# Inputs laid out ahead of the launch, layer 0's keys kept on chip, and past taps summed on VectorE, in a two-layer hybrid decoder step on eight cores

### What does this kernel compute?

```python
D_MODEL = 1024; SEQ = 2048; MEM_LEN = 256; X_HEADS = 4; CONV_A_W = 31; POOL_WINDOWS = (2, 4, 8, 16); D_FF = 2816

def reference(...):
    p_mem_k = einsum('nmd,lde->lnme', mem_prompt, wk_x)      # both layers, also outputs
    p_mem_v = einsum('nmd,lde->lnme', mem_prompt, wv_x)
    prompt outputs = _trunk(x_prompt, p_mem_k, p_mem_v, zero histories, 0, W)
    sample outputs = _trunk(x_sample, cache_mem_k, cache_mem_v, state_convA, state_poolB, state_convD, PAST_LEN, W)

def _trunk(x, mem_k, mem_v, hist_a, hist_b, hist_d, pos0, W):
    # layer 0
    p = _rmsnorm(x, g) @ W['w_in_even'][0]
    za = p[..., :512] * sigmoid(p[..., 512:1024]); zb = p[..., 1024:]
    ca, ha = _causal_dwconv(za, hist_a, W['conv_a_w'][0], W['conv_a_b'][0])    # 31 taps, 30 of them past
    ya = silu(_layernorm(ca, ...))
    yb, hb = _multiscale_pool(zb, hist_b, pos0, W['pool_b_w'][0], W['pool_b_scale'][0])
    x = x + concatenate([ya, yb]) @ W['w_out_even'][0]
    # layer 1
    u, v, gb, gc, hd = split(_rmsnorm(x, g) @ W['w_in_odd'][0])
    yc = _chunk_spatial_gate(u, _layernorm(v, ...), W['ws_c'][0], W['bs_c'][0])
    cd, hdn = _causal_dwconv(gc * hd, hist_d, W['conv_d_w'][0], None)          # 3 taps
    x = x + concatenate([yc, gb * cd]) @ W['w_out_odd'][0]
    # behind the mixer, in both layers
    x = x + _cross_attn(_rmsnorm(x, g), mem_k[layer], mem_v[layer], wq, wo)
    x = x + _swiglu(_rmsnorm(x, g), wg, wu, wd)
    # at the end: _rmsnorm(x, norm_final), and the last rows of za, zb, v and gc * hd as new states
```

### What does the change do?

`kernel()` hands over x, the memory tokens, the states, the parameters, the conv taps and the gate weights already turned, and `w_in_even` in four chunks that each hold the a, g and z columns of 128 channels; the outputs that TensorE turned are stored as they stand and turned by `assemble()`. `pe_x`, `pe_mem`, `pe_kt`, `pe_tok` and `pe_hist` and the transposes of parameters go. `pe_kv` projects keys straight in the layout of `KT`, in eight steps of 256 columns, and VectorE copies the staged result into `KT` and `Vp` (`dve_kv`), so nothing is read back. `dve_hist` sums the past taps on VectorE. The x tiles 2 and 3 are loaded whole, after the histories and the layer-0 weights and staging that share their space are done with; tile 1's first chunk of the input projection is moved ahead of the first convolution. In the sample attention three steps without work are added around the softmax and its transposes in each engine's generator, and the first three value tiles are requested ahead of the first gate and up weights.

```diff
-    x_p = din("x_p", [SEQ, D]); x_s = din("x_s", [NS, D]); mem = din("mem", [256, D])
+    x_t = din("x_t", [4, 128, 8, 512]); x_st = din("x_st", [128, 8, NS]); mem_t = din("mem_t", [128, 8, 256])
+    prm_in = din("prm_in", [128, NPRM]); w4_in = din("w4_in", [128, 128]); win_e = din("win_e", [4, 128, 8, 3, 128])
...
-        Win = av(slots, 0, [128, 8, 1536], BF16)
+        Win = av(slots, 0, [128, 4, 8, 3, 128], BF16)
...
-        kvw = [av(x2w, 0, [128, 8, 512], BF16), av(x2w, 8192, [128, 8, 512], BF16), av(x3w, 4096, [128, 8, 512], BF16)]
         memT = av(x3w, 0, [128, 8, 256], BF16)
-        stg = [av(x3w, 12288 + 2048 * i, [128, 512], F32) for i in range(2)]
-        memB = av(x3w, 4096, [128, 2, D], BF16)
...
+        kvw = [av(x3w, 4096 + 4096 * i, [128, 8, 256], BF16) for i in range(2)]
+        stg = [av(x3w, 12288 + 2048 * i, [128, 2, 256], F32) for i in range(2)]
+        hstA = av(x2w, 0, [128, 4, NS, 30], F32)
+        hstB = av(x2w, 7680, [128, 4, NS, 15], F32)
+        hstD = av(x2w, 11520, [128, 2, 4, NS], F32)
...
-                sp_x(p, 0, s)
-            e.dma_start(out=xsS, in_=x_s[:, :]).then_inc(*T.land("d_xsmp", 0))
-            p.wait_ge("d_win0", 2)
-            for s in range(4):
-                sp_x(p, 1, s)
+                e.dma_start(out=xT[0][:, 2 * s:2 * s + 2, :], in_=x_t[0, :, 2 * s:2 * s + 2, :]).then_inc(*T.land("d_x%d" % s, 0))
+            e.dma_start(out=xS[:], in_=x_st[:, :, :]).then_inc(*T.land("d_xsmp", 0))
+            p.wait_ge("d_win0", 0)
...
+            for k in (0, 4):
+                e.dma_start(out=xT[1][:, k:k + 4, :], in_=x_t[1, :, k:k + 4, :]).then_inc(*T.land("d_xt1", 0))
+            e.dma_start(out=hstA, in_=st_at[:, :, :, :]).then_inc(*T.land("d_hist", 0))
+            e.dma_start(out=hstB, in_=st_bt[:, :, :, :]).then_inc(*T.land("d_hist", 1))
+            e.dma_start(out=hstD, in_=st_dt[:, :, :, :]).then_inc(*T.land("d_hist", 2))
             for t in PT4:
-                if t == 3:
-                    sp_hist(p, 0)
                 for half in range(2):
                     sp_z4(p, t, half)
-                if 0 < t < 3:
-                    sp_x(p, t + 1, 2)
-                    sp_x(p, t + 1, 3)
-                if t < 2:
-                    sp_x(p, t + 2, 0)
-                    sp_x(p, t + 2, 1)
-                if t == 3:
-                    sp_hist(p, 1)
-            e.dma_start(out=o_sa[:, 0:29, :], in_=st_a[:, 1:30, :]).then_inc(*T.land("d_odd", "sa"))
-            e.dma_start(out=o_sb[:, 0:14, :], in_=st_b[:, 1:15, :]).then_inc(*T.land("d_odd", "sb"))
-            e.dma_start(out=o_sd[:, 0:1, :], in_=st_d[:, 1:2, :]).then_inc(*T.land("d_odd", "sd"))
...
+                if t == 0:
+                    p.wait_ge("v_hist", "all")
+                    for k in (0, 4):
+                        e.dma_start(out=xT[2][:, k:k + 4, :], in_=x_t[2, :, k:k + 4, :]).then_inc(*T.land("d_xt2", 0))
+                if t == 1:
+                    p.wait_ge("m_kv", 7)
+                    p.wait_ge("v_vp0", 7)
+                    for i in range(2):
+                        p.wait_ge("d_stg%d" % i, 6 + i)
+                    for k in (0, 4):
+                        e.dma_start(out=xT[3][:, k:k + 4, :], in_=x_t[3, :, k:k + 4, :]).then_inc(*T.land("d_xt3", 0))
...
-        def sp_x(p, t, s):
-            i = xbuf(t, s)
-            if t == 2 and s < 2:
-                p.wait_ge("m_x", (0, s, 1))
-            elif t > 1:
-                p.wait_ge("m_x", (t, s - 2, 1) if s >= 2 else (t - 1, s + 2, 1))
-            p.e.dma_start(out=xs[i], in_=x_p[t * 512 + s * 128:t * 512 + (s + 1) * 128, :]).then_inc(*T.land(xsem(t, s), (t, s)))
...
-            def win(i):
-                src = w_in_even[0].rearrange("(k p) f -> p k f", p=128)
-                for k in range(3):
-                    lo = k * 512 + i * 256
-                    e.dma_start(out=Win[:, :, lo:lo + 256], in_=src[:, :, lo:lo + 256]).then_inc(*T.land("d_win%d" % i, k))
...
+            e.dma_start(out=Win[:, 0], in_=win_e[0]).then_inc(*T.land("d_win0", 0))
...
+            for c in (1, 2, 3):
+                e.dma_start(out=Win[:, c], in_=win_e[c]).then_inc(*T.land("d_win%d" % c, 0))
...
-        def pool_kre(p):
-            e = p.e
-            for mc in range(2):
-                p.wait_ge("d_stg%d" % mc, (3, mc))
-            p.wait_ge("m_hist", ("b", 1))
-            e.dma_start(out=Vp[:], in_=o_pk[0].rearrange("(c p) f -> p c f", p=128)).then_inc(*T.land("d_kre", 0))
-            p.wait_ge("m_kt", 0)
-            e.dma_start(out=Vp[:], in_=o_pv[0].rearrange("(c p) f -> p c f", p=128)).then_inc(*T.land("d_vre", 0))
...
+            for n in range(3):
+                pool_cache(p, l, "v", n)
             pool_gu(p, l, 0)
-            for n in range(7):
+            for n in range(3, 7):
...
-            p.wait_ge("p_const", "ident")
-            pe_x(p, 0, range(4))
-            p.wait_ge("d_r1", C_W30)
-            b = p.bank("prm")
-            e.transpose(out=pb[b][:, 0:128], in_=R1, identity=ident_f[:]).then_inc(*T.tick("m_prm", "prm"))
             p.wait_ge("p_const", "rms")
-            pe_rms(p, "mix0", 0)
-            p.wait_ge("d_xsmp", 0)
-            b = p.bank(("x", S))
-            for kc in range(8):
-                i = e.transpose(out=pb[b][:, kc * NS:(kc + 1) * NS], in_=xsS[:, kc * 128:(kc + 1) * 128], identity=ident_f[0:NS, 0:NS])
-            i.then_inc(*T.tick("m_x", S))
+            b = p.bank(("rms", "mix0", 0))
+            for k in range(8):
+                p.wait_ge("a_sq", ("mix0", 0, k // 2))
+                i = e.matmul(pb[b][:, :], lhsT=ones_rms[:], rhs=hT[0][:, k, :], start=k == 0, stop=k == 7)
+            i.then_inc(*T.tick("m_rms", ("mix0", 0)))
             pe_rms(p, "mix0", S)
             pe_in(p, 0)
-            pe_x(p, 1, (0, 1))
-            p.wait_ge("d_w4", 7)
-            b = p.bank("w4")
-            e.transpose(out=pb[b][:, 0:128], in_=R2, identity=ident_f[:]).then_inc(*T.tick("m_prm", "w4"))
-            pe_x(p, 1, (2, 3))
-            pe_mem(p)
             pe_rms(p, "mix0", 1)
+            pe_in(p, 1, (0,))
             pe_pool(p, 0)
             pe_conv(p, 0)
-            pe_in(p, 1)
-            pe_kv(p, 0)
-            pe_kv(p, 1)
+            pe_in(p, 1, (1, 2, 3))
+            pe_kv(p, 0, 0)
+            pe_kv(p, 0, 1)
             for t in (1, 2):
-                pe_x(p, t + 1, (0, 1))
-                pe_out(p, "m0", Wout_e, yTe, t - 1, (0, 4))
-                pe_x(p, t + 1, (2, 3))
-                pe_out(p, "m0", Wout_e, yTe, t - 1, (4, 8))
+                pe_out(p, "m0", Wout_e, yTe, t - 1)
                 if t == 2:
                     T.drop("evs")
                 pe_rms(p, "mix0", t + 1)
                 if t == 1:
-                    pe_kv(p, 2)
+                    pe_kv(p, 0, 2)
+                    pe_kv(p, 0, 3)
                 pe_pool(p, t)
                 pe_conv(p, t)
+                if t == 1:
+                    pe_kv(p, 0, 4)
+                    pe_kv(p, 0, 5)
                 pe_in(p, t + 1)
                 if t == 1:
                     pe_in_sample(p)
-                    pe_kv(p, 3)
+                    pe_kv(p, 0, 6)
+                    pe_kv(p, 0, 7)
             pe_rms(p, "x0", 0)
             pe_out(p, "m0", Wout_e, yTe, 2)
-            pe_hist(p, 0)
             pe_pool(p, 3)
             pe_conv(p, 3)
-            pe_hist(p, 1)
             pe_rms(p, "x0", 1)
-            pe_tok(p, "sa", lambda c: aS[1][:, c, :], NS, ("v_za", S))
             pe_ln(p, "a", S)
-            pe_tok(p, "sb", lambda c: aS[0][:, c, :], NS, ("a_zb", S))
-            pe_tok(p, "pa", lambda c: zaP[:, c, :], 30, ("v_zh", 3))
-            pe_tok(p, "pb", lambda c: zb[:, c, 512:527], 15, ("a_zb", (3, 3)))
             pe_pool_sample(p)
             p.wait_ge("d_wq", 0)
             pe_q(p, 0, 0, 0, 3)
             pe_out_sample(p, "m0", Wout_e, yS)
             pe_ln(p, "a", 3)
             pe_q(p, 0, 0, 3, 5)
-            pe_kt(p)
             pe_rms(p, "x0", S)
             pe_attn(p, 0, lambda part: pe_out(p, "m0", Wout_e, yTe, 3, part))
             pe_ffn(p, 0)
...
-        def pe_x(p, t, blocks):
-            e = p.e
-            for s in blocks:
-                i = xbuf(t, s)
-                p.wait_ge(xsem(t, s), (t, s if t > 1 else 3))
-                for kq in range(2):
-                    b = p.bank(("x", t, s, kq))
-                    for k4 in range(4):
-                        kc = kq * 4 + k4
-                        inst = e.transpose(out=pb[b][:, k4 * 128:(k4 + 1) * 128], in_=xs[i][:, kc * 128:(kc + 1) * 128], identity=ident_f[:])
-                    inst.then_inc(*T.tick("m_x", (t, s, kq)))
...
-        def pe_hist(p, hf):
-            e = p.e
-            p.wait_ge("p_const", "sel")
-            p.wait_ge("v_hist", ("prod", hf))
-            b = p.bank(("histA", hf))
+        def pe_kv(p, l, q):
+            e = p.e
+            if q == 0:
+                p.wait_ge("d_mem1" if l else "d_mem", 0)
```

(150 more changed lines are left out.)

438 lines of the change are left out of this document (149 added, 289 removed), and 6 rows, old and new, of the table SEMS.

### What did one profiled run look like?

The page is one execution under the profiler, slowest core; times in us unless marked ns, Lnnn a source line. Parts: engine busy times, 40 slices in busy tenths (PEclk is TensorE's granted clock), DMA queues, the critical chain, the costliest instruction groups (busy, mean ns, idle before and its releaser), DMA issues.

```text
span 1931.0 us, 29890 instructions; the slowest of 8 cores (1900.4 to 1931.0 us)
## 1 busy us (share of the span) xinstructions
PE 1835.3 (95%) x11216; PEld 890.8 (46%) x11216; DVE 846.5 (44%) x1480; ACT 635.4 (33%) x1154; POOL 117.4 (6%) x187
## 2 busy tenths in 40 slices
PE   5899999998999999999999999999789999999996
PEld 3444445443344545444444444444334444444444
DVE  3454356454433242252277777454533414124146
ACT  2555646656321101101122122456532110110155
POOL 3000001000110000010100001001011000000000
PEclk8898879999999999999999999999999999999998
DMA  9844163745838462342260003543572624032013
GB/s 191 160 124 97 41 119 59 112 72 76 119 58 120 72 93 34 53 66 34 33 100 1 3 1 59 85 78 53 89 115 49 93 33 66 8 50 42 1 46 131
DMA packets 106137, 136.82 MB, mean 71 GB/s; under 512 B 8262, under 2 KB 78126, under 8 KB 105967
## 3 DMA queue, kind: packets, MB, share of 16 engines
q0 software_dynamic: 82448, 99.76, 35.5%
q1 hardware_dynamic: 21599, 32.96, 5.9%
q10 hardware_dynamic: 1952, 2.21, 0.4%
HBM read 212.67 MB, written 14.58 MB: 118 GB/s over the span
## 4 chain that ended last, share of the span: by engine, by line
PE 87%; DMA 4%; ACT 3%; DVE 2%; issue 2%; SPq 1%; POOL 0%; DVEq 0%; ACTq 0%; POOLq 0%
PE pb L706 81%; DMA slots<-w_in_even 2%; PE pb L953 2%; DMA W<-cv 1%; SPq L488 1%; PE pb L1050 1%; DMA W<-W 1%; DVE hA L1922 1%; PE pb L1146 1%; PE pb L1165 0%; PE pb L813 0%; DVE hA L2316 0%; DMA KT<-x_p 0%; ACT slots L1659 0%; DVE W L2316 0%
## 5 line engine op out<-in xcount | busy, mean ns | idle before, releaser
L706 PE MATMUL pb<-hA,slots 128*128 128x512 bf16 x4456 | 999.6, 385 | 7.7 <-DMA slots<-w_in_even 3.5
L706 PEld LDWEIGHTS pb<-hA,slots 128*128 128x128 bf16 x4456 | 436.9, 99 | 538.3 <-issue 73.4
L2211 DVE TENSOR_TENSOR W<-W,pb 128x512 bf16<-128x512 f32 x168 | 115.6, 688 | 487.1 <-PE pb L706 467.1
L1716 ACT ACTIVATE W<-pb 128x512 f32<-128x512 f32 x168 | 100.4, 598 | 669.2 <-PE pb L706 669.1
L706 PE MATMUL pb<-W,slots 128*128 128x512 bf16 (+1 forms) x1456 | 307.9, 372 | 5.8 <-DVE hA L2316 5.8
L2233 DVE TENSOR_TENSOR xT<-xT,pb 128x512 f32<-128x512 f32 (+1 forms) x264 | 174.3, 671 | 108.0 <-PE pb L706 107.7
L706 PEld LDWEIGHTS pb<-W,slots 128*128 128x128 bf16 x1456 | 141.1, 98 | 165.0 <-issue 7.3
L1922 DVE SCALAR_TENSOR_TENSOR hA<-xT,prm,W 128x512 bf16<-128x512 f32 x192 | 130.8, 746 | 74.9 <-ACT W L1468 74.9
L706 PE MATMUL pb<-slots 128*128 128x512 bf16 x512 | 114.6, 383 | 0.0
L1940 DVE TENSOR_TENSOR xT<-xT,pb 128x512 f32<-128x512 f32 x128 | 84.1, 684 | 69.0 <-PE pb L706 69.0
L1445 ACT ACTIVATE hA<-xT 128x4096 bf16<-128x4096 f32 (+1 forms) x27 | 83.9, 3114 | 21.4 <-DVE xT L2233 11.0
(11 more groups left out here) (282 smaller groups left out, 1320.8 us busy)
## 6 DMA issues: line engine op xcount, KB each, us to landing
W<-ckt POOLq DMA_DIRECT2D x32, 512.0 KB, 6.2
W<-cv POOLq DMA_DIRECT2D x32, 512.0 KB, 10.0
slots<-w_gate POOLq DMA_DIRECT2D x12, 768.0 KB, 10.6
slots<-w_up POOLq DMA_DIRECT2D x12, 768.0 KB, 15.7
slots<-w_down POOLq DMA_DIRECT2D x6, 1536.0 KB, 24.9
W<-W SPq DMA_DIRECT2D x96, 67.5 KB, 2.4
slots<-w_in_odd POOLq DMA_DIRECT2D x10, 512.0 KB, 11.5
slots<-wq_x POOLq DMA_DIRECT2D x8, 512.0 KB, 12.0
```

Of the source, the lines that this page charges most:

```text
L706: inst = p.e.matmul(out, lhsT=l, rhs=r, start=start and i == 0, stop=stop and i == n - 1)
L1716: p.e.activation(out=silu_buf(p), in_=bk(("g", l, f, t))[:, :], func=AF.Silu).then_inc(*T.tick("a_silu", (l, f, t), frees=("g", l, f, t)))
L2211: p.e.tensor_tensor(out=act[:, f - g_first(g), t, :], in0=silu_buf(p), in1=bk(("u", l, f, t))[:, :], op=ALU.mult).then_inc(*T.tick("v_act" ...
```

### How long did it take before?

| | us |
|---|---|
| median of 3 runs | 1917.04 (1914.97 to 1917.14) |
| the profiled execution, its own time | 1933.34 |
| its span (slowest core, 7) | 1931.0 |
| spans of the eight cores | 1900.4 to 1931.0 |
| TensorE busy with matmuls | 1835.3 (95%) |
| VectorE busy | 846.5 (44%) |
| ScalarE busy | 635.4 (33%) |
| GpSimd busy | 117.4 (6%) |
| moved by DMA | 136.82 MB, mean 71 GB/s |

### What was expected?

TensorE was taken to bound the kernel, its matmuls busy 95% of the span; 29 (transposes and sums) + 12 (start) + 14 (sample attention) - 5 (late tile 3) = 50 us, so 1867 us, range 1843 to 1893 us.

### What happened to the run time?

Run time went down by 0.81%.

| | before | after |
|---|---|---|
| median of the runs, us | 1917.09 (1914.97 to 1917.21, 4 runs) | 1900.33 (1899.67 to 1902.56, 4 runs) |
| ratio, with 95% interval | | 0.9919 [0.9903, 0.9934] |
| the profiled execution, its own time | 1933.34 | 1900.70 |
| spans of the eight cores | 1900.4 to 1931.0 | 1889.5 to 1899.1 |

A forecast was written before the change was run, and what follows sets the result against it.

The forecast's parts named there:

- The removed transposes: TensorE's queue, mostly from 82 us on: 44 us of removed work, some 34 us counting, minus 5 us for waits: 29 us gained.
- 10 us had been set aside: Transposes of x tiles 0 and 1, about 10 us, lie under loads and were not counted as gain.
- The late x tile 3: Tile 3's load after the last layer-0 value staging, tile 2's shifted copies behind it on the same queue: 5 us lost.
- The start: Load-bound start: smaller first weight chunk, x tile 1 needing no turning, its first chunk filling the copies' wait: 12 us gained.
- The sample attention: Added empty steps and earlier value loads take about 14 of 21.5 us of TensorE's waits there.
- The strongest way to the other side: Queue stalls at every tile, delayed loads and a low clock eat the 50 us: 1925 us; slower by over 0.2% got 0.03.

### Why was the prediction wrong: the removed work turned into waits on VectorE, a late load and a mask?

The change gained 17 us, a ratio of 0.9919 [0.9903, 0.9934], where 50 us had been forecast. The main cause of the gain is the reordering in the sample attention (five empty steps in the engines' programs, and three value tiles requested earlier): with it alone undone, and everything else as in the kernel after, the kernel took 1916.18 us, a ratio to the kernel before of 0.9992 [0.9981, 1.0002]. The layouts, the keys kept on chip and the taps on VectorE together moved nothing that can be measured, though TensorE had some 32 us less to do. Cut at the same points of TensorE's program, and averaged over the cores, its work fell from 1767.8 to 1733.4 us in that run, its idle time rose from 101 to 129 us and its loss to the clock from 38.8 to 45.0 us: the work that went came back as waits, and for a fifth as a lower clock. The reordering alone in the kernel before was not timed, so its share is known only as what goes when it is taken out.

- **The removed transposes were to bring 29 us. Here the prediction failed.** The removed work was mis-sized first: 44 us is what the rows of core 7 add up to, where overlapping groups count in full and the granted clock was 0.81 and 0.70 for a time (core 0 had 0.98 and 0.90 there). Counted up to the start of the next instruction and at full clock it is 31 to 32 us on every core, of which 15 us lie ahead of the second convolution, where 10 us had been set aside. But even the 32 us brought nothing by themselves. The failing step is "from 82 us on it rarely idles, so work taken from its queue there comes off the end nearly one for one". A rarely idle engine says that the others were ready in time, not by how much. In the kernel before, TensorE's transposes stood between a load or a vector chain and the matmuls that needed it; without them TensorE arrives early and waits. From the second convolution to the end of the third the stretch grew from 65.4 to 79.4 us, with 13.2 us of idle time instead of 2.1 and 6.4 us lost to the clock instead of 0.6.

- **The late x tile 3 was charged 5 us, and cost about twice that.** The prediction set the tile's load, requested behind TensorE's last layer-0 value step, against one output projection of about 17 us; in after that projection takes 14.0 us. That value step ended at 169.2 us, but the request went out at 178.1. It waits until VectorE has copied the staged values, and VectorE had layer norm and pooling of other tiles ahead of that copy. The SyncE queue's waits in after, 100 to 260 us:

```profile
SPq L126 <- DVE Vp L1821: 8.6, 1, 8.6
```

The tile landed at 188.9 us, its sum of squares came 9.8 us late, and the shifted copies behind it on the same queue made the third convolution wait 2.9 us more. With the last two value steps in the middle of tile 2's projection the tile was requested at 162.2 us, both waits went, the stretch shrank by 10.1 us of mean length and the kernel took 1892.95 us, ratio 0.9873 [0.9853, 0.9892]. The prediction had the mechanism and mis-sized it, because it looked at TensorE's and the queue's program and not at what VectorE had in front.

- **A wait that the prediction did not see took 7 to 9 us.** In layer 0's feed-forward VectorE copies the masked gate weights for layer 1. Before, TensorE turned them first and VectorE came to them at 881.0 us. Now VectorE comes at 782 us and waits for GpSimd's mask directly, and GpSimd had weight requests ahead of it, which waited 43.1 us for TensorE to be done with the buffers: 18.5 us of wait on VectorE, 5.4 us on TensorE, and a granted clock of 0.93 from 800 to 850 us. With the copy three steps later the kernel took 1892.94 us, ratio 0.9872 [0.9853, 0.9891]. The Trainium skill says of these queues, in "PSUM — Partial Sum Buffer", section "Engine vs sequencer instructions": "ScalarE/VectorE/GpSimdE queues are strict FIFO." The trace agrees: the mask, whose data landed at 773.0 us, ran at 799.7 us right behind the last weight request, and VectorE's copy followed at 800.4.

- **The start was to bring 12 us; up to the second convolution the kernel gained 8.1 us in all.** TensorE's work up to there fell by 16 us, of which some 3 us are key and value steps that only moved behind, and its idle time rose from 29.6 to 39.7 us. That the start is bound by loads was only half of it. x tile 0 lands at 24.1 us instead of 12.0, beside larger packets of weights (on GpSimd's queue 1,527 bytes a packet in the first 60 us or so of after, 670 before), so that the projection begins at 30.4 us. The Trainium skill says in "DMA: Bandwidth & Descriptors", section "Queues, rings and completion order", that a DMA engine takes turns between its queues by whole packets; that x came later while packets on the other queue grew fits it, but no run here changed their size alone. With the later weights held back x tile 0 landed 6.9 us sooner; the other 5 us are not explained. Taking that much of the lateness away gained nothing: x tile 0 landed at 17.2 us, the weights at 46.8 instead of 36.0 us, and the kernel took 1901.81 us, ratio 0.9919 [0.9900, 0.9939]. Either order of the loads ended the first projection within 1.5 us of the other (53.8 and 52.3 us), so their bytes bound that part, as the prediction said. What it left out stands behind the first projection. There TensorE turned x tile 1 and the memory tokens in the kernel before. In after it has nothing there and waits 4.45 us for the squares and 8.6 us for VectorE's scaling. With the squares moved into the first projection, but ScalarE's scale and VectorE's scaling still behind all of it, the first convolution ended 4.1 us sooner by the traces and the kernel took 1898.13 us, ratio 0.9899 [0.9876, 0.9921], an interval that overlaps after's; how much of the start can be had that way is open.

- **The sample attention was to bring 14 us of the 21.5 us of waits. This was right.** With the reordering undone the kernel takes 16 us more (1916.18 against 1900.33); of the 13.5 us in the mean over the cores, 11.0 us are idle time and 3.1 us clock. Which share belongs to the empty steps and which to the earlier value loads was not tried apart; on the slowest core VectorE's two waits came back with 13.7 us, the wait for value tiles rose from 2.4 to 6.9 us, and one of its waits for ScalarE fell from 7.2 to 2.8 us.

- **Most of the removed work's time could be had by reordering.** With three moves that add no work and remove none on TensorE (the two value steps, the copy and the squares), the profiled execution took 1880.81 us, 20 us under after's, and three of its four times lie from 1878 to 1881 us. The moves were not put into the kernel before. Two of the three waits that they take away are not in it: it idles 2.1 us in the stretch to the end of the third convolution, and in the feed-forward of layer 0, from 530 to 1010 us, its one wait is 0.7 us.

- The strongest way to the other side, stalls at every tile and a low clock that eat the gain, was closer than the forecast: the stalls did come, at tile 1, at tile 3 and in the feed-forward. The clock did take a part: TensorE's loss to it was 38.8 us before, 45.0 us with the reordering undone, 41.9 us after and 31.3 us with the three moves. It rose and fell with the stalls.

### What carries over to other kernels?

Work removed from the busiest engine comes off the end only as far as the others can follow: for each removed block, look at what the engine does next, and by how much that was ready ahead of time, on VectorE's and ScalarE's programs as well as on the queues. Where helper work hands over to another engine through a queue that runs in order, put the consumer late: two such hand-overs here, the copy ahead of a load and the mask, took some 15 us, about half of what the removed work was worth. When a change mixes a large removal and a small reordering, time them apart; here the whole gain went when the small one was taken out. And look at every core before a row of one core is added up: the clock of core 7 was not that of the others.

### What did the runs show of the hardware?

Beside a short stall the granted clock of TensorE falls for a while, so that a wait costs more than its idle time. The wait of 5.4 us in the feed-forward ended at 801.6 us. TensorE's granted clock was 1.00 from 790 to 800 us, 0.50 (1.2 GHz, the lower of its two levels) from 801 to 806 us, and 1.00 again from 810 to 850 us; over the 50 us from 800 on that is 0.93, 3.5 us more. All eight cores show the stall and the fall, and none does with the wait removed. Over the whole kernel the three moves took away 13.7 us of idle time and gave back 10.6 us of clock beside it.
